# An encoder layer in fp32: where one half of the S5 output matrices is built, and what the matrix engine does around the router

### Which function is being tuned?

```python
h = rmsnorm(x) @ w_in                       # q | k | v | u | gate_A | gate_B
A = rmsnorm(softmax(q1 k1 + bias) v - lam * softmax(q2 k2 + bias) v)   # 8 heads
y = Re(C_f h_f) + Re(C_b h_b) + D * u       # S5: 64 groups of 16 channels, 64 complex states, both directions
s = gelu(y) * sigmoid(gelu(y) @ w_glu)
x = x + (sigmoid(gate_A) * (A @ w_attn_up) + sigmoid(gate_B) * (s @ w_ssm_up)) @ w_out
for e in range(16):                         # top 2 experts inside the best of 4 groups
    x = x + combine[:, e] * ((silu(t @ w1[e]) * (t @ w3[e])) @ w2[e])  # t = rmsnorm(x)
```

### Which lines change?

The powers are kept in a layout by chunk, with a negated imaginary plane, and `z_build` makes five operations of six (one of 1024 elements a partition, four of 512). GpSimd's Z has two buffers, and its builds wait one chunk less. TensorE's output products for a chunk go to two banks, halves of the rows and quarters of the columns in turn. `keep_busy` issues products that nothing reads, at the start and around the router. The sigmoids of gate quarters 1 and 2 are put off to the units 48 and 49. The products for the lags stand ahead of the transposes of V. The last quarter of x is added and turned by halves. Five expert weight tiles are loaded from unit 92 on, the distance table at unit 35 and not 5.

```diff
-C0 = 51
+
+CHUNK_AT = [51, 53, 55, 57, 59, 61, 63, 65]
+
+Z_AT = {48: (0, 0), 54: (0, 1), 56: (0, 2), 58: (0, 3), 60: (0, 4), 62: (0, 5), 64: (0, 6), 66: (0, 7)}
...
+EARLY = 92
...
-        pw = at("pw", "A1", 8 * K1, [P, 9, 2, GRP])
+        pw = at("pw", "A1", 8 * K1, [P, 3, 2 * NPC, STEPS + 1, PC])
-        Z = [at(f"Z{d}", "A2", 4 * K1 * d, [P, 2, PC, P]) for d in range(2)]
+        Z0 = at("Z0", "A2", 0, [P, 2, STEPS, PC, GP])
+        Z1 = [at("Z1a", "A2", 4 * K1, [P, 2, STEPS, PC, GP]), at("Z1b", "A4", 4 * K1, [P, 2, STEPS, PC, GP])]
...
         def z_build(e, link, d, ch, tmp):
 
             dj = d * PAIRS + PC * ch
-
-            def powers(ri):
-                k0, dk = (1, 1) if d == 0 else (8, -1)
-                return view(pw, (k0 * 2 + ri) * GRP + dj, [[1, PC], [dk * 2 * GRP, STEPS], [0, GP]])
-
-            def coef(ri):
-                return view(c_in, ri * GRP * GP + dj * GP, [[GP, PC], [0, STEPS], [1, GP]])
-
-            def out(ri):
-                return view(Z[d], ri * PC * P, [[P, PC], [GP, STEPS], [1, GP]])
-            t0 = view(tmp, 0, [[P, PC], [GP, STEPS], [1, GP]])
-            cmul(e, link, out(0), out(1), powers(0), powers(1), coef(0), coef(1), t0, neg=True
-                 ).then_inc(z_ready[d], 1)
+            k0, step = (1, PC * GP) if d == 0 else (1, -PC * GP)
+            s0 = 0 if d == 0 else (STEPS - 1) * PC * GP
+
+            def powers(plane, stride):
+                return view(pw, (plane * 2 * NPC + d * NPC + ch) * PW1 + k0 * PC,
+                            [[stride * 2 * NPC * PW1, 2], [PC, STEPS], [1, PC], [0, GP]])
+
+            def coef(ri, stride):
+                return view(c_in, ri * GRP * GP + dj * GP, [[stride * GRP * GP, 2], [0, STEPS], [GP, PC], [1, GP]])
+            out = view(zt, s0, [[STEPS * PC * GP, 2], [step, STEPS], [GP, PC], [1, GP]])
+            link(e.tensor_tensor(out, powers(0, 0), coef(0, 1), ALU.mult))
+            for part in range(2):
+                half = view(zt, 512 * part + s0, [[step, STEPS], [GP, PC], [1, GP]])
+                t = view(tmp, 0, [[PC * GP, STEPS], [GP, PC], [1, GP]])
+                pw_ = view(pw, ((1 + part) * 2 * NPC + d * NPC + ch) * PW1 + k0 * PC, [[PC, STEPS], [1, PC], [0, GP]])
+                co = view(c_in, (1 - part) * GRP * GP + dj * GP, [[0, STEPS], [GP, PC], [1, GP]])
+                link(e.tensor_tensor(t, pw_, co, ALU.mult))
+                ins = e.tensor_tensor(half, half, t, ALU.add)
+                if part == 0:
+                    link(ins)
...
@@ SyncE, the loop over the units
                                  ).then_inc(s_load, 16)
-                if n == 5:
+                if n == 35:
+                    sp.wait_ge(rows_turned, NA + 1)
                     sp.dma_start(dist[:], io["dist"]).then_inc(late_load, 16)
...
                     sp.dma_start(n2g[:], io["norm2_pairs"]).then_inc(r_load, 16)
+                if 0 <= n - EARLY < 5:
+                    if n == EARLY:
+                        sp.wait_ge(m_ready, 4)
+                    sp.dma_start(buf[n - EARLY][:], source(0, n - EARLY)).then_inc(landed2[n - EARLY], 16)
                 if n == last("GLU", 1) + 7:
...
@@ SyncE, experts
                 if p == 0:
-                    for U in range(PU):
-                        if U == 0:
-                            sp.wait_ge(m_ready, 4)
-                        elif 5 <= U < 8:
+                    for U in range(5, PU):
+                        if U < 8:
...
@@ TensorE
             def turn_new_x(f):
-                evacuated(pe, B_OUT + f)
+                if f < 3:
+                    evacuated(pe, B_OUT + f)
                 if f:
                     pe.wait_ge(xnT_ready, f)
-                for k in range(4):
-                    for tt in range(TT):
+                for tt in range(TT):
+                    if f == 3:
+                        pe.wait_ge(xn_last, tt + 1)
+                    for k in range(4):
                         ins = nc.tensor.transpose(view(mis, k * S + tt * P, [[1, P]]),
...
                 for k in range(4 * f, 4 * f + 4):
+                    if k == KT - 2:
+                        pe.wait_ge(xnT_rest, 1)
                     for tt in range(TT):
...
+
+                for _ in range(times):
+                    mm(acc[:, bank, 0:P], ident[:], ident[:], start=True, stop=True, skip_group_check=True)
 
             def turn_x(q):
...
+            keep_busy(17, 3)
             turn_x(0)
             turn_x(1)
+            keep_busy(9, 3)
 
...
+                    for ri in range(2):
+                        for j in range(PC):
+                            ins = mm(view(mis, 1024 + 256, [[1, P]], 32 * j, 32),
+                                     view(cbd[d], (ri * PC + j) * 32, [[1, 32]]), V[d][:, ri, j],
+                                     start=ri == 0, stop=ri == 1)
+                    ins.then_inc(lag_done, 1)
                     if i:
                         pe.wait_ge(wt_ready, i)
                     for ri in range(2):
                         for j in range(PC):
                             ins = nc.tensor.transpose(view(mis, (ri * PC + j) * P, [[1, P]]), V[d][:, ri, j], ident[:])
                     ins.then_inc(v_turned, 1)
-                    for ri in range(2):
-                        for j in range(PC):
-                            ins = mm(view(mis, 1024 + 256, [[1, P]], 32 * j, 32),
-                                     view(cbd[d], (ri * PC + j) * 32, [[1, 32]]), V[d][:, ri, j],
-                                     start=ri == 0, stop=ri == 1)
-                    ins.then_inc(lag_done, 1)
                 i = n - A0 - 1
...
-                ch, odd = divmod(n - C0, 2)
-                if 0 <= ch < NPC and not odd:
+                if n in CHUNK_AT:
+                    ch = CHUNK_AT.index(n)
                     pe.wait_ge(t_in[ch % 2], 16 * STEPS * (ch // 2 + 1))
                     for d in range(2):
                         pe.wait_ge(z_ready[d], ch + 1)
                     if ch == 0:
                         pe.wait_ge(scan_done, 1)
-                        pe.wait_ge(o_ready, 1)
+                        pe.wait_ge(o_ready, 2)
                     else:
                         pe.wait_ge(yr_out, ch)
                     for r in range(2):
                         for t in range(4):
-                            mm(view(mis, P * r, [[1, P]], 32 * t, 32), U[:, 2 * PC * ch + 4 * r + t], Tm[ch % 2][:, 4 * r + t],
+                            mm(view(mis, 512 * r, [[1, P]], 32 * t, 32), U[:, 2 * PC * ch + 2 * t + r], Tm[ch % 2][:, 2 * t + r],
                                start=True, stop=False)
-                        for d in range(2):
-                            for ri in range(2):
+                    for d in range(2):
+                        z = Z1[ch % 2] if d else Z0
+                        for ri in range(2):
+                            for r in range(2):
                                 for t in range(4):
-                                    j, g2 = 2 * r + t // 2, t % 2
-                                    ins = mm(view(mis, P * r, [[1, P]], 32 * t, 32),
-                                             view(H, d * (HD + 64) + PAIRS * ri + PC * ch + j, [[64, CHUNKS]], 64 * g2, 64),
-                                             view(Z[d], (ri * PC + j) * P, [[1, P]], 64 * g2, 64),
+                                    ins = mm(view(mis, 512 * r, [[1, P]], 32 * t, 32),
+                                             view(H, d * (HD + 64) + PAIRS * ri + PC * ch + t, [[64, CHUNKS]], 64 * r, 64),
+                                             view(z, ri * PC * P + t * GP, [[PC * GP, STEPS], [1, GP]], 64 * r, 64),
                                              start=False, stop=d == 1 and ri == 1)
...
+            spare = 2 * ((B_OUT + 2) % 2)
+            evacuated(pe, B_OUT + 2)
+            keep_busy(4, spare)
             turn_new_x(3)
+            keep_busy(3, spare)
             router_logits(3)
+            keep_busy(14, spare)
@@ ScalarE
                     if kind == "GB":
...
                         own(g_hi)
+                if n in (48, 49):
...
-                        evacuated(act, B_OUT + f)
+                        if f < 3:
+                            evacuated(act, B_OUT + f)
                         if f >= 2:
                             act.wait_ge(ssq_out, 2 * (f - 1))
                         for tt in range(TT):
+                            if f == 3:
+                                act.wait_ge(xn_last, tt + 1)
                             a(xsq[:, tt, f % 2], xn[:, tt, 512 * f:512 * f + 512], ACT.Square,
                               accum_out=ssq[:, 4 * tt + f:4 * tt + f + 1]).then_inc(ssq_out, 1)
                     if n == LAST[B_OUT + f] + LAG + (1 if f < 3 else 0):
                         act.wait_ge(xn_turned, f + 1)
-                        a(xnT[:, 4 * f:4 * f + 4], view(mis, 0, [[1, 4 * S]]), ACT.Copy).then_inc(xnT_ready, 1)
+                        nk = 4 if f < 3 else 2
```

(113 more changed lines are left out.)

15 lines of the change are left out of this document (8 added, 7 removed).

### What did one profiled run look like?

How to read it: one execution, slowest core, us unless ns; L and a number is a source line. 1 busy time by engine, 2 the same in 40 slices (tenths; PEclk the granted TensorE clock), 3 DMA queues, 4 the chain that set the end, 5 groups by cost and what they waited for, 6 DMA issues and landing times.

```text
span 1636.1 us, 20423 instructions
## 1 busy us (share of the span) xinstructions
PE 1524.2 (93%) x8346; PEld 859.9 (53%) x8346; DVE 639.4 (39%) x678; ACT 379.2 (23%) x455; POOL 293.0 (18%) x257
## 2 busy tenths in 40 slices
PE   6999999999999999989999998988988988989986
PEld 5977778778777988853433433323323323224221
DVE  6769784887996574330121111201210110111111
ACT  6445555664225544301000000000000000000000
POOL 0467848825761000000000000000000000000000
PEclk9999999999999999989999999999999999999999
DMA  8694447346666665799999999999999999999998
GB/s 297 202 210 129 130 131 191 117 138 186 193 187 199 199 222 180 309 381 414 427 426 427 427 427 428 426 428 427 427 428 427 428 427 427 428 427 428 427 427 331
DMA packets 156630, 527.30 MB, mean 322 GB/s; under 512 B 42624, under 2 KB 53504, under 8 KB 107920
## 3 DMA queue, kind: packets, MB, share of 16 engines
q1 hardware_dynamic: 156560, 526.33, 83.6%
HBM read 521.05 MB, written 5.18 MB: 322 GB/s over the span
## 4 chain that ended last, share of the span: by engine, by line
PE 62%; DMA 21%; DVE 11%; ACT 3%; SPq 2%; issue 1%; DVEq 0%; ACTq 0%
DMA buf<-in_w 20%; PE acc L907 17%; PE acc L901 9%; PE acc L575 8%; PE acc L577 8%; PE acc L576 8%; PE mis L831 4%; DVE wlo L1248 3%; PE acc L859 3%; ACT whi L988 1%; ACT sc L1073 1%; PE mis L672 1%; DMA raw<-in_w_in 1%; SPq L457 1%; SPq L508 1%
## 5 line engine op out<-in xcount | busy, mean ns | idle before, releaser
L907 PE MATMUL acc<-buf,gT 128*64 128x512 f32 x2048 | 473.8, 599 | 34.9 <-DMA buf<-in_w 34.4
L907 PEld LDWEIGHTS acc<-buf,gT 128*64 128x64 f32 x2048 | 134.1, 136 | 357.5 <-issue 245.5
L1248 DVE TENSOR_TENSOR wlo<-raw,whi 128x2048 fp32r<-128x2048 f32 x100 | 247.3, 2473 | 158.5 <-ACT whi L988 157.3
L988 ACT ACTIVATE whi<-raw 128x2048 fp32r<-128x2048 f32 x100 | 191.9, 1919 | 288.1 <-PE acc L577 273.6
L901 PE MATMUL acc<-buf,hT 128*64 128x512 f32 x928 | 211.0, 597 | 21.8 <-DMA buf<-in_w 12.9
L575 PE MATMUL acc<-whi,xh 128*128 128x512 f32 x448 | 179.3, 400 | 0.0
L576 PE MATMUL acc<-wlo,xh 128*128 128x512 f32 x448 | 175.3, 391 | 0.0
L577 PE MATMUL acc<-whi,xl 128*128 128x512 f32 x448 | 175.2, 391 | 0.0
L901 PEld LDWEIGHTS acc<-buf,hT 128*64 128x64 f32 x928 | 66.0, 136 | 147.0 <-issue 107.7
L1608 DVE TENSOR_TENSOR hid<-sgm,acc 128x512 f32<-128x512 f32 x16 | 11.0, 688 | 325.3 <-PE acc L907 325.3
L1585 DVE TENSOR_TENSOR xo<-acc,xo 128x1024 f32<-128x1024 f32 x60 | 73.5, 1225 | 141.1 <-PE acc L859 141.1
(11 more groups left out here) (286 smaller groups left out, 1741.0 us busy)
## 6 DMA issues: line engine op xcount, KB each, us to landing
buf<-in_w SPq DMA_DIRECT2D x380, 1024.0 KB, 26.0
raw<-in_w_in SPq DMA_DIRECT2D x64, 1024.0 KB, 5.6
raw<-in_w_out SPq DMA_DIRECT2D x16, 1024.0 KB, 5.0
raw<-in_w_attn_up SPq DMA_DIRECT2D x8, 1024.0 KB, 6.0
raw<-in_w_ssm_up SPq DMA_DIRECT2D x8, 1024.0 KB, 5.1
Tm<-lag_scratch SPq DMA_DIRECT2D x64, 64.0 KB, 4.6
raw<-in_w_glu SPq DMA_DIRECT2D x4, 1024.0 KB, 5.0
extra<-in_w SPq DMA_DIRECT2D x4, 1024.0 KB, 14.4
```

Of the source, the lines that this page charges most:

```text
L907: ins = mm(acc[64 * h:64 * h + 64, int(w == "w3")], gT[:, 2 * k + i, SLOTS * e2:SLOTS * e2 + SLOTS], b[:, 1024 * i + 512 * h:1024 * i + 51 ...
L988: a(whi[:, n % SPL], raw[:, n % RAW], ACT.Copy).then_inc(hi_ready, 1)
L1248: tt_(wlo[:, n % SPL], raw[:, n % RAW], whi[:, n % SPL].bitcast(F32), ALU.subtract).then_inc(lo_ready, 1)
```

### How fast was the old version?

| | us |
|---|---|
| median of 3 runs | 1636.54 (1634.66 to 1637.72) |
| profiled execution, its own time | 1638.29 |
| span of the profile | 1636.1 |
| PE busy | 1524.2 (93%) |
| VectorE busy | 639.4 (39%) |
| ScalarE busy | 379.2 (23%) |
| GpSimd busy | 293.0 (18%) |
| HBM, mean over the span | 322 GB/s |

### What was predicted before the run?

TensorE was taken to set the pace up to about 702 us, then memory for the experts. S5 output 4, attention 5, start 1 and mixer to experts 4 make 14 us: 1636.5 - 14 = 1622.5 us, range 1611 to 1633.

### Did it help?

New time over old: 0.9928, so faster.

The changed kernel took 1623.5 us, the median of six runs (1620.3 to 1624.5), beside 1634.9 us for the kernel before in six runs (1630.4 to 1637.7). The ratio is 0.9928, with a 95% interval of 0.9911 to 0.9945: 11.4 us faster. The profiled executions differ by more, 1636.1 us before and 1618.5 us after, for a reason that the experiments show.

What follows compares the result with a forecast made beforehand.

Steps and rivals of the forecast that it cites:

- The S5 output: From 391 to 482 us VectorE, also paying for GpSimd, sets the pace; fewer operations, an earlier build and two banks gain 4 us.
- the attention: In the attention, putting two gate sigmoids off removes most of TensorE's 3.2 us wait, another like it, part of slow products: 5 us.
- the part between the mixer and the experts: Between mixer and experts, 19 us at a granted clock of 0.64; full clock, x by halves and early tiles gain 4 us.
- the start: At the kernel's start, the unread products warm the engine: 1 us.
- The experts only pass on when they start: Behind about 702 us experts wait for memory; only an earlier start counts, as long as the queue stays full.
- most of that wait: In the attention, later sigmoids take away most of TensorE's 3.2 us wait behind a gate sigmoid with its 1.28 us table load.
- the slow products: In the attention, TensorE's next eight products after the sigmoid wait take 2.05 us; part of that should go.
- three reasons: Between mixer and experts: clock kept up and x turned by halves (some 5 us earlier), five tiles loaded early so memory follows.
- 34 x 47 / 427: In the 34 us behind the experts' start, memory moves 380 GB/s against 427 later, counted as 3.7 us.
- The way to the other side: Unread products and added waits delay the router's path, wider GpSimd operations lengthen VectorE's S5 sum: about 1641 us; slower, chance 0.05.

### Why the total held, and where the steps did not

The forecast was 14 us faster, and 11.4 us were measured. The main cause of the outcome is a handful of separate savings on TensorE's own path up to the experts. ("Units" are the 100 weight pieces of the mixer, by number.) Three of them were measured by doing each alone on the kernel before, whose median in the same measurement was 1635.4 us:

- the unread products: 1631.1 us, ratio 0.9977;
- the lag products ahead of the transposes: 1630.6 us, ratio 0.9977;
- the later sigmoids: 1630.8 us, ratio 0.9984.

By the ratios, which are not the quotients of these medians, these are 0.62% together, some 10 us of 11.4; by the medians they would be 4.3, 4.8 and 4.6 us. The S5 output adds 3.2 us in the trace (114.8 to 111.6 us between units 51 and 66), nearly the same in a second trace, of the changed kernel without the early expert tiles (111.8); it was not done alone. That makes 13 us by parts against 11.4 us in all, a difference that the intervals of the parts, up to 2 us on either side each, cover.

That the total came near is in part luck. Two terms were too large (the attention by 2.4 us, the part between the mixer and the experts by 1.7), the start was too small by 1.2 us, and a change that brought 3.8 us had no term at all. The forecast time of 1622.5 us lies even nearer to the measured 1623.5, because the kernel before took 1634.9 us in the six runs beside it and not the 1636.5 that the sum began with.

**The experts only pass on when they start: right.** In the traces of eight kernels, before, after and six variants, it is 914.4 to 915.4 us from the first expert product to the end of the span, whatever stood ahead. Whatever is won before that point is kept in full.

**The S5 output, 4 us: about the size, in part by another road.** The prediction said that VectorE sets the pace because it also pays for GpSimd, and that is shown: in the changed kernel with six of GpSimd's eight builds left out, the stretch falls from 111.6 to 100.4 us and VectorE's operations on 512 elements to 0.69 us. It put the gain on fewer operations, a build moved forward and TensorE's products in two banks. Fewer operations gave nothing in the steady part: from unit 55 to 63 it is 61.9 us after the change and 62.0 before. VectorE's build took 6.0 us and not 7.8, but the sum behind it took 2.04 us and not 0.42, beside GpSimd's wider operation. The 3.2 us lie at both ends of the stretch. Some 2 come from TensorE's shorter chunk (2.90 to 2.01 us where nothing waits), at the chunks behind units 51, 53 and 65. Some 0.9 come from GpSimd's build moved forward: VectorE's last build had GpSimd no longer beside it and took 4.1 us and not 8.6, so TensorE did not wait for it behind unit 65. With GpSimd's builds left out of both kernels TensorE's part is worth 7.3 us; most of that is waited away. The order of the products, the two banks, the layout of Z and the earlier build were not tried apart. "SBUF — State Buffer" in the Trainium skill, under "Who interferes with whom", says that a VectorE instruction with two SBUF inputs contends with a GpSimd instruction that reads SBUF; the trace agrees, with 0.69 us alone and 1.16 us on average beside GpSimd.

**The attention, 5 us: too much.** The prediction was that putting two gate sigmoids off takes away most of a TensorE wait of 3.2 us, of another like it, and part of eight products that took 2.05 us. Two steps failed. The first is "most of that wait": it fell from 3.16 to 2.12 us only. The gate is now copied at the place of the sigmoid, and both take 1.03 us, so that what left this path is the table load of 1.28 us. Where the clock never falls, the two gaps between units in which TensorE waits, work included, are 4.46 and 4.73 us with the old sigmoids and 3.19 and 3.64 us with the late ones. The second is the slow products: they ran at the lower clock and were taken for a part of every execution, while in others with the old sigmoids the clock was low for 3.4 us or not at all. At equal clock it is some 2 us between units 38 and 48 (80.3 us against 78.1 to 78.7 where the clock never falls), and the ratio of that part alone says 2.6.

**The start, 1 us: too little.** Without the unread products, unit 2 started at 35.8, 34.7, 34.7 and 33.1 us in four traces; with them at 32.2 to 32.8 us. That is 2.2 us on average, and most of the spread is gone too.

**The order of the lag products, left out: the largest miss.** It was in the diff and the prediction gave it no term; alone it brought 0.23%, 3.8 us (1630.6 us against 1635.4). TensorE shows no idle time there. The work between two units alternated between products of 32 columns, transposes of 128, 32 again and 128 again. With the two kinds of 32 side by side, most of the 16 steps take 2.28 and not 2.56 us. "TensorEngine Tiling (Array Packing)" in the Trainium skill, under "Key Properties", states that changing the tiling mode drains the engine. The trace agrees in that a step with fewer changes is 0.28 us shorter; which part of that is the drain no run here separates.

**Between the mixer and the experts, 4 us: too much, and one of three reasons wrong.** The two profiles show 4.1 us less there (19.3 to 15.2 us), but over all traces it is 18.6 us on average without the unread products and 16.2 with them, 2.3 us less. The clock was worth most of it. With the unread products the stretch is 16.5 to 16.7 us where the clock is low for 3.4 us and 15.2 where it stays full; without them it was 17.8 to 19.3 us at 10.2 to 13.7 us of low clock. Turning x by halves brings the router's products 0.9 us nearer to the last unit, but its worth for the experts is open: no run without it has the same work at the same clock. The early expert tiles gave nothing: without them 915.1 us to the end as with them, ratio 0.9923 against 0.9928. The step that failed is the reading of 380 GB/s behind the experts' start as a loss of 3.7 us. In the kernel before, 17 of the first 20 tiles had landed when the experts began and the 20th landed 5.3 us later; from then on loads waited for buffers to come free, and that is the dip. In the changed kernel 15 had landed and the 20th landed after 9.9 us, so there was no dip, and tile 121 landed 257.3 and 257.6 us behind the start. "34 x 47 / 427" counted nothing that could be won.

**The way to the other side, some 1641 us: not taken, though both of its parts are in the traces.** It said that the unread products stand on the router's path and that GpSimd's wider operations lengthen VectorE's sum. With the unread products alone they did hold the router up by 1 us, in a trace in which most of the last ones ran at the lower clock. And VectorE's sum of U and dsk grew from 0.43 to 1.58 us on average. Both were smaller than what the same changes won.

**The two profiles differ by 17.6 us, the medians by 11.4.** The profile of before happened to have 6.8 us and 13.7 us of low clock and the latest start of four, and its execution was 3.4 us slower than the median of six. That of after had twice 3.4 us of low clock, none of it around the router, the earliest start, and the shortest time of six, 3.2 us under the median. Where the clock differs from one execution to the next, one trace is a draw, and a term read from rows at low clock has to be taken for less than it shows.

### What carries over to other kernels?

Where an engine is busy without a gap, look at the order of its small operations before you call the time fixed: products of the same column count side by side saved 0.28 us a step here. Before you count a dip of the memory rate as a loss, ask whether the loads were only held until buffers came free, and whether the distance from there to the end would change; here it did not. And a part that shortens one engine's work beside another that sets the pace pays only where the other is not late: some 2 of 7.3 us here, until GpSimd's share of VectorE's time is taken away. When two engines get in each other's way, an operation moved or widened on one can lengthen another on the other, so compare the whole cycle and not the changed operations alone.

### What did the hardware show beyond that?

The clock of the matrix engine at the same point of the same code differs between executions. In kernels without the unread products the full clock came at 18.0 us of the span in two traces (in one of them it fell again for 3.4 us from 21.4 us on), at 23.6 and at 26.0 us, with them at 12.1 to 14.2 us. In the attention the same waits led to 0, 3.4 or 6.8 us at the lower level. The times of the kernel before span 1630.1 to 1638.3 us over 25 runs, those with the unread products alone 1630.1 to 1632.1 over ten.

An operation of 1024 elements on VectorE took 1226 ns alone and two of 512 took 1386, so widening saved 0.16 us a build. The operation on 512 elements that suffered most beside GpSimd, in the kernel before, lost 0.9 us (1.59 against 0.69).
